# Head cycle of a recurrence mixer: order of the first gate piece, of two output gates, and of two small GpSimd sums

**Trace summary.** How to read it: one execution, slowest core, us unless ns; L and a number is a source line. 1 busy time by engine, 2 the same in 40 slices (tenths; PEclk the granted TensorE clock), 3 DMA queues, 4 the chain that set the end, 5 groups by cost and what they waited for, 6 DMA issues and landing times.

```text
span 747.5 us, 12446 instructions; the slowest of 8 cores (741.7 to 747.5 us)
## 1 busy us (share of the span) xinstructions
PE 629.7 (84%) x4184; PEld 356.0 (48%) x4184; DVE 294.8 (39%) x507; ACT 258.5 (35%) x423; POOL 100.2 (13%) x186
## 2 busy tenths in 40 slices
PE   0375599779587676899999769999999999999995
PEld 0134356446364343455555345555555555444464
DVE  1278626329268262454344553212122212112333
ACT  1447544665556315022222656121111121112111
POOL 2000404503516233000000000100000000000000
PEclk9997699899799878799999989999999999999998
DMA  8998755303509844198353033556666322000203
GB/s 193 225 196 152 149 98 99 73 22 59 128 7 149 201 127 145 18 243 191 58 99 57 1 57 57 96 96 109 110 108 104 64 39 39 1 0 1 113 39 132
DMA packets 18077, 72.05 MB, mean 96 GB/s; under 512 B 2400, under 2 KB 7648, under 8 KB 13024
## 3 DMA queue, kind: packets, MB, share of 16 engines
q0 software_dynamic: 7440, 44.70, 35.7%
q1 hardware_dynamic: 10576, 26.55, 11.3%
HBM read 108.07 MB, written 7.86 MB: 155 GB/s over the span
## 4 chain that ended last, share of the span: by engine, by line
PE 73%; DMA 8%; ACT 6%; issue 6%; DVE 4%; POOL 3%; DVEq 0%; ACTq 0%; POOLq 0%; SPq 0%
PE ps L464 42%; PE ps L679 13%; PE ps L655 5%; DMA ring<-w_head 4%; PE ps L664 4%; DMA pstr<-poolM 3%; PE ps L522 2%; PE ps L630 2%; PE ps L508 1%; ACT hT L744 1%; DVE ntmp L970 1%; POOL Xb L1188 1%; POOL sbf L1179 1%; ACT hT L738 1%; ACT BBt L818 1%
## 5 line engine op out<-in xcount | busy, mean ns | idle before, releaser
L464 PE MATMUL ps<-hT,ring 128*128 128x512 bf16 (+1 forms) x1728 | 331.1, 352 | 9.8 <-DVE modT L900 8.1
L464 PEld LDWEIGHTS ps<-hT,ring 128*128 128x128 bf16 x1728 | 170.6, 100 | 157.9 <-issue 24.3
L1106 DVE TENSOR_TENSOR actT<-ps,silt 128x512 bf16<-128x512 f32 (+1 forms) x66 | 39.7, 602 | 147.8 <-PE ps L464 138.6
L874 ACT ACTIVATE silt<-ps 128x512 f32<-128x512 f32 (+1 forms) x66 | 34.6, 525 | 143.4 <-PE ps L464 142.9
L679 PE MATMUL ps<-actT,fow 128*128 128x512 bf16 (+1 forms) x396 | 72.2, 344 | 0.0
L1099 DVE SCALAR_TENSOR_TENSOR xT<-ps,modT,xT 128x512 f32<-128x512 f32 (+1 forms) x48 | 31.3, 661 | 94.8 <-PE ps L679 72.9
L712 ACT ACTIVATE sqb<-xT 128x512 bf16<-128x512 f32 (+1 forms) x48 | 25.9, 555 | 107.6 <-DVE xT L1099 73.5
L679 PEld LDWEIGHTS ps<-actT,fow 128*128 128x128 bf16 x396 | 38.8, 98 | 32.8
L1179 POOL TENSOR_SCALAR sbf<-Xb,eout,ein 128x128 bf16<-128x128 f32 x64 | 30.1, 481 | 109.2 <-DVE Xb L1049 71.9
L478 PE MATMUL ps<-scT,first 128*128 128x2 bf16 x384 | 11.9, 165 | 34.3 <-DMA first<-w_ada 27.8
L664 PE MATMUL ps<-mergedT,ring 128*128 128x512 bf16 (+1 forms) x192 | 38.7, 364 | 0.0
(11 more groups left out here) (138 smaller groups left out, 705.4 us busy)
## 6 DMA issues: line engine op xcount, KB each, us to landing
first<-w_ada POOLq DMA_DIRECT2D x12, 1024.0 KB, 11.1
ring<-wffin POOLq DMA_DIRECT2D x11, 1024.0 KB, 10.0
xT<-x SPq DMA_DIRECT2D x8, 1024.0 KB, 15.5
ring<-w_mrg POOLq DMA_DIRECT2D x8, 768.0 KB, 11.3
fow<-wffout POOLq DMA_DIRECT2D x6, 704.0 KB, 13.9
y<-xT SPq DMA_DIRECT2D x8, 512.0 KB, 3.0
ring<-w_head POOLq DMA_DIRECT2D x4, 768.0 KB, 15.6
invb<-invc SPq DMA_DIRECT2D x4, 640.0 KB, 5.3
```

Of the source, the lines that this page charges most:

```text
L464: ins = pe.matmul(pt[:, 0:n], w[:, kc, :], hT[:, kc, t0:t0 + n], start=kc == 0, stop=kc == KC - 1)
L874: act.activation(silt[:, N[it] % 2, 0:n], ps_of(it, 0)[:, 0:n], AF.Silu, bias=0.0, scale=1.0).then_inc(a_ff, 1)
L1106: dve.tensor_tensor(actT[:, j, t0:t0 + n], ps_of(it, 1)[:, 0:n], silt[:, N[it] % 2, 0:n], ALU.mult).then_inc(v_act, 1)
```

**Old kernel.**

| what | value |
|---|---|
| median of 3 runs | 749.9 us (749.7 to 749.95) |
| the profiled execution's own time | 749.03 us |
| its span, first to last instruction, slowest core | 747.5 us |
| spans of the 8 cores | 741.7 to 747.5 us |
| TensorE busy over the span | 629.7 us, 84% |
| VectorE, ScalarE, GpSimd busy | 294.8, 258.5, 100.2 us |
| share of TensorE in the chain that ended last | 73% |
| head cycles 0, 1, 2 (from the first `tr` to the next) | 101 to 155, 155 to 203, 203 to 247 us |
| 182 to 200 us: TensorE busy, granted clock | 11.90 of 18 us, 0.81 |
| 200 to 210 us: TensorE busy, granted clock | 6.77 of 10 us, 0.83 |

**Task.**

```python
zq, zf_fwd, zf_bwd, zi, zog, zpool, zga, zgb = split(h @ w_in, SPLITS)
f = lbd + (1 - lbd) * sigmoid(zf)          # per direction; logf = log(f), k = 1 - f
# scan: S_t = diag(f_t) S_{t-1} + k_t v_t^T,  o_t = S_t^T q_t, by chunks with b = cumsum(logf)
o = o_f + flip(o_b)
o = o * rsqrt(mean(o * o, axis=-1) + EPS) * norm_g
o = o * silu(zog)
o_b = pool_minus_self(zpool) @ pool_w * pool_scale
merged = sigmoid(zga) * (o @ w_branch_a) + sigmoid(zgb) * (o_b @ w_branch_b)
```

**Change tried.** The second half of a head's cycle gets another order. The first gate piece of head 2 and 3 (`pf`, tg 0) is multiplied after the outputs `po`, and evicted by a new ScalarE item `se` behind the reciprocal roots of `nm`. Output gates 2 and 3 move, within cycle 0, from ahead of the backward scan to behind the exponentials of both directions. The pooling columns go 0, 5, 5 to the cycles where they went 3, 3, 4. GpSimd's sums into `lin` are done at the scan items `gs` and no longer at the exponential items `ge`. A weight load that followed a `pq` of these cycles is issued at the next `ge` or `end`.

```diff
--- before.py
+++ after.py
@@ -124,11 +124,11 @@
         order += [("sc", hh, 0, 1), ("sc", hh, 1, 1), ("pq", nx, 0), ("sc", hh, 2, 1)]
         order += [("u", hh, 0, 0), ("u", hh, 0, 1), ("st", hh, 0), ("pq", nx, 1), ("gs", nx, 0), v[nx][0], ("ada", 5 + 2 * hh)]
         order += [("u", hh, 1, 0), ("u", hh, 1, 1), ("st", hh, 1)] + on[1] + [("pq", nx, 2), v[nx][1]]
-        order += [("zog", 2), ("zog", 3)] if hh == 0 else []
         order += [("gs", nx, 1), ("ge", nx, 0), v[nx][2], ("u", hh, 2, 0), ("u", hh, 2, 1), ("st", hh, 2)] + on[2]
-        order += zp[3 * hh:3 * hh + 2] + [("ge", nx, 1), ("ada", 6 + 2 * hh), zp[3 * hh + 2]]
+        order += [[], zp[0:2], zp[5:7]][hh] + [("ge", nx, 1), ("ada", 6 + 2 * hh)]
+        order += [[("zog", 2), ("zog", 3)], zp[2:4], zp[7:9]][hh] + [("end", hh)] + [("po", hh, tg) for tg in range(3)]
         order += [("pf", nx + 1, 0)] if hh < 2 else [zp[9]]
-        order += [("end", hh)] + [("po", hh, tg) for tg in range(3)] + [("nm", hh, tg) for tg in range(3)]
+        order += ([zp[4]] if hh == 1 else []) + [("nm", hh, tg) for tg in range(3)] + ([("se", nx + 1)] if hh < 2 else [])
     order += [("mg", 0, 0), ("tr", 3, 0, 0), ("tr", 3, 0, 1), ("mg", 0, 1)] + [("sc", 3, tg, 0) for tg in range(3)]
     order += [("tr", 3, 1, 0), ("tr", 3, 1, 1), ("mg", 0, 2), ("on", 2, 0), ("sc", 3, 0, 1), ("sc", 3, 1, 1)] + p1[0]
     order += [("sc", 3, 2, 1), ("u", 3, 0, 0), ("u", 3, 0, 1), ("st", 3, 0), ("on", 2, 1), ("ada", 11)] + p2[0] + p1[1]
@@ -430,7 +430,12 @@
                 through[k] = full(it, PSUM_OF[it[0]] - 1)
         BEGINS = {it: k for k, it in begins.items()}
         NEXT_IN = {wprev[k]: k for k in range(len(wblocks)) if wprev[k] is not None}
-        LOAD_AFTER = {it: NEXT_IN[k] for k, it in ends.items() if k in NEXT_IN}
+        LOAD_AFTER = {}
+        for k, it in ends.items():
+            if k in NEXT_IN:
+                if it[0] == "pq" and ORDER.index(("tr", 0, 0, 0)) < ORDER.index(it) < ORDER.index(("mg", 0, 0)):
+                    it = next(q for q in ORDER[ORDER.index(it):] if q[0] in ("ge", "end"))
+                LOAD_AFTER.setdefault(it, []).append(NEXT_IN[k])
 
         def wtile(k, o, shp):
             n_el = int(np.prod(shp))
@@ -768,14 +773,15 @@
                         act.activation(SGt[:, dr, c], SGt[:, dr, c], AF.Sigmoid, bias=hb[:, 1 + dr, g:g + 1],
                                        scale=1.0).then_inc(a_sg, 2 - g)
                     act.activation(q32[:, c], q32[:, c], AF.Identity, bias=hb[:, 0, g:g + 1], scale=1.0).then_inc(a_q, 2 - g)
-                elif kind == "pf" and it[1] > 0:
-                    _, hh, tg = it
+                elif (kind == "pf" and it[1] > 0 and (it[1] < 2 or it[2] > 0)) or kind == "se":
+                    hh = it[1]
+                    tg = it[2] if kind == "pf" else 0
                     t0, n, g = TGS[tg]
                     for dr in range(2):
                         act.wait_ge(a_lf, 2 * (hh - 1) + dr + 1)
                         act.wait_ge(v_kd, 2 * (hh - 1) + dr + 1)
-                        act.wait_ge(t_full, full(it, dr))
-                        act.activation(SGt[:, dr, t0:t0 + n], ps_of(it, dr)[:, 0:n], AF.Sigmoid, bias=0.0,
+                        act.wait_ge(t_full, full(("pf", hh, tg), dr))
+                        act.activation(SGt[:, dr, t0:t0 + n], ps_of(("pf", hh, tg), dr)[:, 0:n], AF.Sigmoid, bias=0.0,
                                        scale=1.0).then_inc(a_sg, 1)
                 elif kind == "gl":
                     hh = it[1]
@@ -1138,7 +1144,7 @@
                     load_block(wb_of["zp"])
                     load_block(wb_of[("h", 2)])
                     pool.memset(sct[:].rearrange("p a b -> p (a b)"), 0.0).then_inc(p_z, 1)
-                if kind == "ge":
+                if kind == "gs":
                     _, hh, dr = it
                     if hh >= 1:
                         pool.wait_ge(a_cs, 4 * (hh - 1) + 2 * dr + 2)
@@ -1153,6 +1159,8 @@
                         pool.wait_ge(p_h1, hh + 1)
                         pool.tensor_tensor(lin[:, 1, :], h1c[:], BBt[:, 1, :].rearrange("p (c t) -> p c t", t=CH)[:, :, CH - 1],
                                            ALU.add).then_inc(p_lm, 1)
+                elif kind == "ge":
+                    _, hh, dr = it
                     if dr == 1:
                         pool.wait_ge(a_cs, 4 * hh + 4)
                         if hh >= 2:
@@ -1191,7 +1199,8 @@
                     pool.wait_ge(v_qq, 8)
                     load_block(wb_of[("m", 2)])
                 if it in LOAD_AFTER:
-                    load_block(LOAD_AFTER[it])
+                    for k in LOAD_AFTER[it]:
+                        load_block(k)
                 if kind == "ff" and it[2] == 2 and it[1] % 2 == 0 and 2 <= it[1] <= 12:
                     pool.wait_ge(v_mg, 24)
                     load_block(wb_of[("fo", it[1] // 2 - 1)])
```

**Forecast.** In the head cycles TensorE idles at seams and the chain runs through the small engines. Cycle 0 -5.3, cycle 1 about -1.6, the pooling matrix 0: together -6.9, so 743.0 us, range 739.0 to 747.5.

**After the run.** New time over old: 0.9978, so close to no change.

Over 20 runs of each, the changed kernel took 747.72 us and the kernel before 749.34 us (medians). The ratio is 0.9978, with a 95% interval of 0.9968 to 0.9989: faster by 0.2%, where 0.9% had been forecast. A ratio is taken over the fast runs alone, those without a die at a lowered clock, against runs of the kernel before from the same session, and so need not be the quotient of two medians.

A forecast was written before the change was run, and what follows sets the result against it.

The forecast's parts named there:

- Cycle 0 ends 5.3 us earlier: Cycle 0: gate pieces that began at 156.03 begin near 150.7, with three pooling columns of 1.7 us gone: -5.3 us.
- Cycle 1 ends 1.6 us earlier, with two more pooling columns in it: Cycle 1: carries two of the moved pooling columns in what was idle time and still ends about 1.6 us earlier.
- TensorE idles some 4 us in cycle 0 for the modulation columns' weights: Cycle 0: nothing stands between updates and modulation columns, whose weights land near 128, so TensorE idles some 4 us.
- the forecast's other side: Late merge weights delay merge gates and pstr 4 us; half-clock output gates in cycle 0 lose 6: about 752 us; slower 0.09.
- The pooling matrix: I count 0, between -1.9 and +2: After cycle 2: pstr issued about 1.9 us earlier, merge weights some 4 us later on the same engines; counted 0.
- the late backward sum in cycle 1: Cycle 1: GpSimd's backward sum, which ScalarE waits for, came only at 188.02, behind the state copies; no separate size.

The follow-up runs named there:

- GpSimd's part alone: Kernel before, with only GpSimd's sums at the scan items and loads held to the next exponential item, order and evictions as before: 746.70 us, ratio 0.9981.

**Why the prediction was wrong.**

**The main cause of the small gain.** The change won 6.8 us up to head 3's second gate piece and gave 3.9 us back before the first pooling product, because it also made GpSimd issue the merge weights 5.6 us later. That left the DMA engines at a share of 0.17 for 5 us in front of a full stretch, and the pooling matrix, at the end of that stretch, was there for TensorE 18.3 us after its issue where it had been 14.1. Over both parts the median core won 2.3 us (158.8 to 156.5), and the kernel's time, that of the slowest core, fell by 1.6 us (749.34 to 747.72). With only these two loads put back ahead of the sum, the pooling products came 4.2 us earlier and the kernel took 0.9921 (0.9889 to 0.9952) of the time before, against 0.9978 for the change as made.

**"Cycle 0 ends 5.3 us earlier."** The size was right, the reason only in part. Cycle 0, from one second gate piece to the next, went from 54.4 to 48.7 us. The forecast credited the new order: outputs ahead of the gate piece, exponentials ahead of the Silu evictions. With the new order alone the cycle was 51.4 us, with GpSimd's earlier sums alone 49.1 us, so that the sums alone would have given nearly all of it.

**"Cycle 1 ends 1.6 us earlier, with two more pooling columns in it."** It was 1.0 us, from 47.8 to 46.8. GpSimd's part alone, with no columns added, gave 2.8 us there, and 0.5 us in a kernel that had the earlier sums but the loads as before, where most cores ran at the lower clock behind the wait. That the two cycles add up to -6.8 against the -6.9 of the forecast is therefore in part luck.

**"TensorE idles some 4 us in cycle 0 for the modulation columns' weights."** It did so for 4.5 to 6.6 us on the eight cores, and came back at a lowered clock: the output gates behind it took 10.3 us (median) and not 8.8, so 1.5 us more where the forecast's other side had 6. The wait was priced into the sum, but not seen as the term that cancels the reordering. With the columns moved behind the output gates the wait was at most 0.2 us and the cycle fell by 5.9 us; with the merge weights early as well, the kernel took 0.9879 (0.9846 to 0.9912) of the time before.

**"The pooling matrix: I count 0, between -1.9 and +2."** This is the step that failed. The issue came only 0.6 us earlier (counted from head 3's gate piece, 42.8 to 42.2) and not 1.9; on every core GpSimd's ten state scalings, which stand ahead of it, took 7.83 to 7.85 us instead of 6.86 to 6.88. And the late merge weights, 5.6 us later and not 4, cost 3.9 to 4.2 us. The prediction named the cause, but set it against the earlier issue as if the two were alternatives. In these traces the DMA engines are full from there to the landing (shares of 0.98 to 1.06), so the gap ahead of that stretch came out at its end, though the matrix itself was issued earlier. The sum through the gates was -6.9 forecast and -6.8 measured; the missing term is the +3.9 behind it. The prediction's own case for a slower kernel had this term ("hold up the merge gates and pstr by their full 4 us"), but only together with a further loss of 6 us in cycle 0, of which 1.5 us came; and 743.0, 4 and 6 make 753, where it says about 752.

The Trainium skill, page "DMA: Bandwidth & Descriptors", section "Issuing engines are not separate DMA queues", says that transfers started by the scalar, sync or gpsimd engine all run on the same 16 DMA engines and interleave. The traces agree: weights that GpSimd issues 5.1 us earlier (30.0 to 24.9) shorten the wait for a transfer that SyncE issues, from 18.3 to 14.4 us.

**What a late sum had really cost.** The forecast named the late backward sum in cycle 1, but gave it no price of its own. With the sums at the scans and the old order, 8.1 us were won over two cycles, or 5.8 us where the loads stayed as before but for the merge weights. The sum releases ScalarE's second exponential, that releases VectorE's product, and the product stands ahead of the small add that frees a PSUM bank; TensorE's wait there fell from 3.76 to 1.03 us in cycle 0, and the matmuls behind it ran at full clock (1.89 and not 3.57 us for 8). Of the 5.3 us won in cycle 0, 2.7 are this wait and 1.7 the clock behind it.

**What stays open.** Beside the sums, with the merge weights early, the new order is worth 0.5 us in the traces (152.6 to 152.1 us from head 1's gate piece to the pooling products), and the two times, 0.9939 (0.9916 to 0.9962) and 0.9921 (0.9889 to 0.9952) of the time before, do not separate. Nothing was run on whether the late Sigmoid, for which TensorE waits 1.83 us, is worth its place. Nor is it known why the ten state scalings took 1.0 us longer in every kernel with the earlier sums, and in none without them.

**What to carry to other kernels.**

When work moves between items of an engine that also issues transfers, list every transfer that stands behind it in that engine's order, and look at the DMA share where it will now be issued: a small sum that waits 3 us for a scan holds back 1.5 MB of weights. In front of a full DMA stretch that ends in a wait, count DMA idleness as time (here loads 5.6 us later cost 3.9 to 4.2 us), and put the loads ahead of the wait. When a change has two halves, price each alone: here both halves shortened the same wait. And where filler work is moved away, look for a load that it used to hide: here TensorE then waited 4.5 to 6.6 us for it.

**What the runs showed of the hardware.**

Whether TensorE came back from a wait at full or at half speed differed between cores at the same length of wait. In the kernel with the new order alone, at the same place in cycle 1, core 0 and core 1 both waited 2.03 us:

```profile
193.79 3.61 PE L464 MATMUL ps<-hT,ring 128*128 128x512 bf16 x16 [2.03 <-DVE modT L901]
```

```profile
189.53 5.30 PE L464 MATMUL ps<-hT,ring 128*128 128x512 bf16 x16 [2.03 <-DVE modT L901]
```

With the old order, where 8 matmuls stand behind the wait, the shorter waits went with full speed: behind 3.61 us idle they took 1.89 us (the granted clock of the 8 us around it was 1.00, the level of 2.4 GHz), behind 3.84 us in another kernel 3.57 us (0.79 over its 8 us), and behind 1.03 us 1.89 us on all eight cores. So a wait of 2 to 4 us can have a second price of about 1.7 us that some cores pay and some don't, and a change that shortens it also evens out the cores: cycle 0 was 53.4 to 54.8 us long before, and 48.9 to 49.2 with the earlier sums alone.
